# A change of issue order: the Pool engine gathers four u tiles, then four v tiles

### What does this kernel compute?

```python
expert = jnp.take_along_axis(cand_e, top_i, axis=-1)
gate = jax.nn.softmax(top_s, axis=-1)
act = jax.nn.gelu(jnp.einsum('thkd,td->thk', u_tab[expert], xt))
return jnp.einsum('thk,thkd->td', gate * act, v_tab[expert])
```

### Which lines change?

The order of Pool's issues alone: within each pair, eight rounds of four u tiles and then four v tiles, where one u tile and one v tile took turns. Rings, waits, bytes and all other engines' instructions are the same. In the first pair and the last round, with one kind of tile, the order is as it was.

```diff
+RUN = 4
...
-            for j in range(PAIR):
+            for r in range(0, PAIR, RUN):
                 if n < NP:
-                    q = 32 * n + j
-                    if q >= URING:
-                        pool.wait_ge(dot_done.sem, q - URING + 1)
-                        pool.sem_inc(pool_gate.sem, 1)
-                    gather(uring[:, q % URING, :], u_tab, ids[n % 2][:, j:j + 1], u_in[q % URING])
+                    for j in range(r, r + RUN):
+                        q = 32 * n + j
+                        if q >= URING:
+                            pool.wait_ge(dot_done.sem, q - URING + 1)
+                            pool.sem_inc(pool_gate.sem, 1)
+                        gather(uring[:, q % URING, :], u_tab, ids[n % 2][:, j:j + 1], u_in[q % URING])
                 if n > 0:
-                    q = 32 * (n - 1) + j
-                    if q >= VRING:
-                        pool.wait_ge(v_used.sem, q - VRING + 1)
-                        pool.sem_inc(pool_gate.sem, 1)
-                    gather(vring[:, q % VRING, :], v_tab, idv[(n - 1) % 3][:, j:j + 1], v_in[q % VRING])
+                    for j in range(r, r + RUN):
+                        q = 32 * (n - 1) + j
+                        if q >= VRING:
+                            pool.wait_ge(v_used.sem, q - VRING + 1)
+                            pool.sem_inc(pool_gate.sem, 1)
+                        gather(vring[:, q % VRING, :], v_tab, idv[(n - 1) % 3][:, j:j + 1], v_in[q % VRING])
```

### Where does the old version spend its time?

How to read it: one execution, slowest core, us unless ns; L and a number is a source line. 1 busy time by engine, 2 the same in 40 slices (tenths; PEclk the granted TensorE clock), 3 DMA queues, 4 the chain that set the end, 5 groups by cost and what they waited for, 6 DMA issues and landing times.

```text
span 1729.7 us, 19101 instructions
## 1 busy us (share of the span) xinstructions
PE 997.8 (58%) x5988; PEld 591.7 (34%) x5988; DVE 1099.3 (64%) x2822; ACT 300.9 (17%) x830; POOL 981.5 (57%) x1028
## 2 busy tenths in 40 slices
PE   5887378776562437887674337987664333333334
PEld 5766366443330005655351005654340000000000
DVE  6431698877465797878456766879456767574420
ACT  4432242140100004224010004314010000000000
POOL 0000246677565667456656676556567777777752
PEclk9898789896775658999786658999785556555675
DMA  7312699999999999999999999999999999999985
GB/s 262 112 47 98 222 353 365 406 396 409 409 410 410 395 372 394 409 408 402 410 409 408 382 409 409 408 409 352 411 409 409 409 410 410 409 389 410 409 328 213
DMA packets 171173, 626.59 MB, mean 362 GB/s; under 512 B 19008, under 2 KB 19008, under 8 KB 170816
## 3 DMA queue, kind: packets, MB, share of 16 engines
q0 software_dynamic: 147456, 536.94, 79.1%
q1 hardware_dynamic: 23616, 88.43, 13.5%
HBM read 624.24 MB, written 1.05 MB: 362 GB/s over the span
## 4 chain that ended last, share of the span: by engine, by line
DMA 27%; DVE 21%; issue 16%; PE 16%; POOL 14%; DVEq 3%; ACT 2%; POOLq 0%; ACTq 0%; SPq 0%
PE ps L401 15%; DMA vring<-in_v_tab,small 14%; DMA uring<-in_u_tab,small 12%; DVE uring L1223 9%; POOL uring L1621 7%; POOL vring L1621 7%; DMA keysT<-in_keys 1%; DVE sel L1186 1%; DVE sel L1190 1%; DVE small L1194 1%; DVE small L1166 1%; DVE small L1155 1%; ACT gd L1308 0%; DVE small L1176 0%; DVE sel L1169 0%
## 5 line engine op out<-in xcount | busy, mean ns | idle before, releaser
L1223 DVE CUSTOM_DVE_ANT_0 uring<-uring,ps 128x1024 f32<-128x1024 f32 x512 | 620.1, 1218 | 364.1 <-DMA uring<-in_u_tab,small 338.1
L401 PE MATMUL ps<-vring,wmat 128*32 128x512 f32 x2048 | 397.1, 915 | 597.9 <-DMA vring<-in_v_tab,small 597.9
L1621 POOL DMA_INDIRECT uring<-in_u_tab,small x512 | 493.8, 964 | 415.6 <-DVEq L1208 198.7
L1621 POOL DMA_INDIRECT vring<-in_v_tab,small x512 | 487.4, 952 | 314.9 <-issue 136.8
L401 PEld LDWEIGHTS ps<-vring,wmat 128*32 128x32 f32 x2048 | 78.4, 143 | 850.1 <-issue 847.9
L401 PE MATMUL ps<-hnT,wring 128*128 128x128 f32 x1536 | 193.1, 285 | 5.6 <-DMA wring<-in_w_blocks 3.5
L401 PEld LDWEIGHTS ps<-hnT,wring 128*128 128x128 f32 x1536 | 183.0, 198 | 25.0 <-issue 12.1
L401 PE MATMUL ps<-wring,hnT 128*128 128x256 f32 x448 | 112.1, 402 | 6.1 <-DMA wring<-in_w_blocks 5.3
L401 PEld LDWEIGHTS ps<-wring,hnT 128*128 128x128 f32 x448 | 87.3, 203 | 32.0 <-issue 11.1
L401 PE MATMUL ps<-gd 128*128 128x128 f32 x544 | 72.5, 283 | 20.1 <-ACT gd L1308 20.1
L401 PEld LDWEIGHTS ps<-gd 128*128 128x128 f32 x544 | 67.8, 195 | 40.0 <-ACT gd L1308 24.3
(11 more groups left out here) (279 smaller groups left out, 1098.5 us busy)
## 6 DMA issues: line engine op xcount, KB each, us to landing
wring<-in_w_blocks SPq DMA_DIRECT2D x152, 512.0 KB, 7.7
uring<-in_u_tab,small POOLq DMA_INDIRECT x512, 8.6
vring<-in_v_tab,small POOLq DMA_INDIRECT x512, 8.4
cols<-in_cols SPq DMA_DIRECT2D x2, 1085.0 KB, 7.7
rows<-in_rows SPq DMA_DIRECT2D x2, 998.0 KB, 10.4
h<-in_x SPq DMA_DIRECT2D x2, 512.0 KB, 5.2
keysT<-in_keys SPq DMA_DIRECT2D x2, 512.0 KB, 11.9
cst<-in_cst SPq DMA_DIRECT2D x1, 776.0 KB, 5.2
```

Source lines behind the costliest of these rows:

```text
L401: return nc.tensor.matmul(o, a, b, start=start, stop=True, skip_group_check=True)
L1223: V.tensor_tensor_reduce(row_, row_, xp, 1.0, 0.0, ALU.mult, ALU.add, dots[:, j:j + 1]).then_inc(dot_done.sem, 1)
L1621: nc.gpsimd.indirect_dma_start(dst, None, table, bass.IndirectOffsetOnAxis(ap=index, axis=0)).then_inc(done.sem, 16)
```

### How long did it take before?

| | before |
|---|---|
| time, median of three runs | 1730.59 us (1729.47 to 1731.53) |
| the profiled execution's own time | 1731.49 us |
| its span in the profile | 1729.7 us |
| busy: VectorE, TensorE, Pool | 1099.3, 997.8, 981.5 us |
| read from HBM | 624.24 MB, of it 536.94 MB moved by the gathers' queue |
| gathers | 512 of u, 512 of v |

### What was expected?

The DMA engines were taken to bound the kernel between ramp and last round; 10 us gained from v waits and 8 or 9 us lost to u waits nearly cancel, giving 1729 us, 1717 to 1741 in 8 cases of 10.

### Faster or slower?

The kernel now needs 0.70% more time.

The changed kernel takes 1741.58 us (median of 10 runs, 1737.17 to 1746.53), the kernel before 1729.6 us beside it (10 runs, 1726.32 to 1732.78). The ratio is 1.0070, with a 95% interval of 1.0055 to 1.0085: 12 us slower. The profiled execution after took 1743.47 us, with a span of 1741.6 us against 1729.7 us.

The account below looks back on a forecast made before the run.

Parts of the forecast that it names:

- The DMA engines bound the middle: Between the ramp and last round, most slices stand at 408 to 411 GB/s; reordering the same bytes gains nothing there.
- The slack of v tiles grows: Earliest v reissue goes from 10 positions to 13, u from 12 to 14, 14, 10, 10; v waits shrink, u waits grow.
- The u waits grow by 80 to 90 us: In busy stretches, each second u tile waits 2.5 us more, perhaps 80 to 90 us together, costing 8 or 9 us.
- A tenth of every waited microsecond reaches the DMA engines: Gathers in flight cover the rest; 100 us less v waits gives 10 us, nearly cancelling the u waits' 8 or 9.
- The ramp at the start and the last round: The kernel's start and its last round of v tiles were to keep their order and their time.
- The strongest way to the slower side: VectorE holds 6 slots through each burst, Pool withholds up to three v tiles; 9 us cost without gain, about 1740 us.

### Why was the prediction wrong?

The main cause of the 12 us is that six u slots are too few for runs of four while VectorE is loaded. Pool issues in order, so when it must wait for a dot inside a run of u tiles, it holds back the v tiles behind them, whose slots are free, and the DMA engines run short. The number that shows it: on a common base, with a weight ring of 3 chunks, runs of four cost 14.0 us against one u and one v tile in turn with six u slots (1751.2 and 1737.16 us), and 4.4 us with seven (1736.35 and 1731.97 us).

Step by step:

- *The DMA engines bound the middle, and the order changes nothing where the other engines are lightly loaded.* Held: from 1380 to 1470 us both kernels move 410 GB/s.
- *The slack of v tiles grows, that of half the u tiles falls from 12 gathers to 10, so v waits shrink and u waits grow.* Held in direction: Pool's v wait for the matmuls went from 135.3 to 22.8 us, its u wait for the dot from 78.1 to 248.4 us.
- *The u waits grow by 80 to 90 us.* Failed: they grew by 170 us. A tile's distance in gathers is not the whole of it. The u tiles of a run come one right behind the other; in one loaded stretch the dots stood 2.1 and 2.4 us apart, in both kernels, where Pool can issue every 1.24 us. So a run of u tiles waits at each tile, and the v tiles, which Pool before issued between the dots, come only after it: four v slots were free by 791.6 us, and Pool filled the first of them at 799.24 us. In that stretch, from 790 to 805 us, the rate was 280 GB/s against 405 GB/s for the same work before, which alone is 4.6 us.
- *A tenth of every waited microsecond reaches the DMA engines, so 100 us less of v waits gives back 10 us, which cancels the 8 or 9 us that the u waits cost.* This is the step that turned the sign. The v waits did fall by 112 us, and no run shows that this was worth anything. One speaks against it: with one u and one v in turn and five u slots instead of six, the v waits fell by 52 us and the u waits rose by 88; a tenth of both makes 3.6 us of cost, a tenth of the u waits alone 8.8 us, and 9.3 us were measured. The waits changed sides more than they vanished: v and u wait for the matmuls and the dot together were 213 us before and 271 us after. A Pool that is ahead of the DMA engines must stop somewhere, and a stop costs only when the gathers in flight run out in it: before, in the stretch just named, a stop of 3.10 us at a v tile left the rate at 405 GB/s. In the four kernels on the common base the slowest had the least v wait (24.5 us) and the fastest the most (167.8 us), and the two between, with 29.5 and 166.4 us, took the same time within a microsecond.
- *The ramp at the start and the last round, of v tiles alone, keep their time.* Held: the first dot starts at 203.70 us before and at 203.43 us after, and from TensorE's last group of v tiles ahead of the last round to the end it is 69.7 and 70.4 us. Between the two lie 1456.3 us before and 1467.8 us after, which is 11.5 of the 12 us.
- *The strongest way to the slower side* (VectorE holds its six slots through each burst, Pool is blocked at a u tile and withholds up to three v tiles; the cost comes without the gain; about 1740 us) comes nearest to what happened, at 1741.58 us. The sum set a credit against it that no row showed, and all times more than 0.2% slower together got a chance of 0.30. That its 1740 us came so close is in part luck: the u waits grew twice as much as the sum had it, and each microsecond of them cost less, 12 us for 170.

Two counter-checks. With one in turn, as before, but five u slots, which makes every u distance 10, the kernel took 1740.0 us: the missing slack costs 9 us with nothing bunched. With runs of two (two u tiles, then two v tiles), which give every u tile its distance of 12, it took 1736.9 us, a ratio of 1.0028: 5 us remained. So a smaller part of the cost stays: the 5 us of runs of two, and the 4.4 us of runs of four with seven slots. In the profiled executions 3.3 and 3.1 us of it lie between the first dot and the last round. Distance may explain some of the second, since one u tile in four still has 11 gathers against 14 for one in turn, but not the first. What causes this part was not isolated and stays open.

How far the queue covers a stop can be estimated. The very first gather meets little before it (98 GB/s moved in the slice from 130 to 173 us): Pool began it at 199.14 us and VectorE its dot at 203.70 us, in the kernel before:

```profile
199.14 1.07 POOL L1621 DMA_INDIRECT uring<-in_u_tab,small  x1 [198.69 <-DVEq L1208]
...
203.70 1.22 DVE L1223 CUSTOM_DVE_ANT_0 uring<-uring,ps 128x1024 f32<-128x1024 f32 x1 [4.98 <-DMA uring<-in_u_tab,small]
```

That is 4.6 us from the start of the issue, where the median gather, counted from the same point, took 8.4 to 8.6 us to land: by this estimate some 4 us of a landing are time behind other gathers, and that is the cover. After the issue itself it was 3.5 us. The Trainium skill, page "DMA: Bandwidth & Descriptors", section "Anatomy of one DMA — SWDGE (gpsimd) path", puts one DMA of this path at about 2.0 us plus its bytes at 436 GB/s, an estimate of 3.2 us for 512 KB. The trace's first gather, 3.5 us, agrees with that.

The Trainium skill, page "Trainium Kernel Development and Optimization", section "Best Practices", says that consistent bubbles can mean SBUF or PSUM ran out. The runs agree: a seventh u slot, which didn't fit without giving up a weight chunk, was worth 14.9 us in runs of four.

### What carries over to other kernels?

When one in-order queue feeds two rings, a run of issues into one ring holds back the other, so a run must be short against the slots of the ring whose reader is the slower one; here runs of four cost 14.0 us at six slots and 4.4 at seven. Do not credit a wait that goes away: in a queue that runs ahead of the DMA engines, waits move from one ring to the other, and only the rate that the DMA engines reach in that stretch tells whether a stop cost anything. Count a reader's own pace as well as distances: tiles that come one right behind the other are read one at a time, with all that the reader does between. To place a cost, compare the kernels at a moment of equal work.

### What was not expected of the hardware?

Bytes moved and tiles landed place a cost differently. In the last 110 us the kernel before moves 300 GB/s, runs of four 290 with six slots, 291 with seven and 295 with six slots and a weight ring of 3, and runs of two 280, as if the end were slower in every bunched order. Yet from TensorE's last group ahead of the last round to the end, seven of the eight kernels take 69.2 to 70.4 us in their profiled executions; only runs of two take 72.5 us. Over the whole execution a tile also takes longer to land, a median of 9.7 us in runs of two against 8.4 to 8.6 us before, which fits bytes that have moved for tiles that have not landed yet.

A weight ring of 3 chunks in place of 4, with all else as it was, cost 6 to 7 us with one in turn (1737.16 us, ratio 1.0037) and 8 to 10 us in runs of four (1751.2 against 1741.58 us, ratios 1.0119 and 1.0070).
